# Moving six bias additions from GpSimd to VectorE in the tile loop of an eight-core decoder step

## The chip, the cores and the metric

The kernel runs on the 8 cores of one Trainium2 chip, four on each die. All cores run the same program on their own share of the tokens, with no exchange between them. The metric is the device time of the slowest core, in microseconds (us). Each core has a matrix engine (PE, TensorE), whose weight loads are told apart as PEld, a vector engine (DVE, VectorE), an activation engine (ACT, ScalarE), a general engine (POOL, GpSimd) and a sync engine (SP, SyncE) that mostly issues transfers. Each engine works through its own list of instructions in order, and engines meet only at semaphores.

## The reference, cut to what matters

The reference is one decoder layer for a prompt of 2048 tokens and eight single sample tokens: a normed input, a large input projection, a matrix-memory recurrence (mLSTM) beside a gated chunk MLP, an output projection, and a gated channel mixer. What the change touches is the projection of keys, values and gates for all tokens that come before a core's own 256. With a per-token factor `rstd` (one over the root mean square of the token), a per-channel gain and a per-channel shift, it is

```
h    = rmsnorm(x, g_norm1) * (1 + sc1) + sh1
proj = h @ w_in                    # q, k, v, o, i, f, u, s
```

so that `proj = rstd * (x @ (gain * w_in)) + sh1 @ w_in`. The last term is the same for every token. The kernel calls it `bias`: a row of 1028 numbers for values and keys (four heads of 128 values and a column of ones, and 512 keys) and eight more for the gates. The values are later weighted by gate factors, and a product of keys and weighted values over all earlier tokens gives the matrix memory with which the core's own tokens start.

## The kernel before, in words

**Tiles.** The prompt is cut into 16 tiles of 128 tokens, rotated so that tiles 0 to 13 (`NP` = 14) are those before a core's own and tiles 14 and 15 are its own. For each tile `t` PE computes 1038 columns in three PSUM banks, as three products of fp32 halves (`tile_product`, L1584 to L1592): 8 steps of 3 windows of 3 matmuls, 72 in all. Tiles alternate between two sets of three banks. PE starts tile `t` when tiles up to `t-2` have been stored (`kv_evac`, L1638) and `xp_lo` of tile `t` is there (L1643).

**ACT in tile t** makes the high half `xp_hi` of tile `t+1` (L708). It may start when tile `t-1` is done on PE, since it writes the buffer that this tile read. After it ACT issues the load of tile `t+3` (L712 to L714), which waits until both halves of tile `t+1` exist. In program order, the next tile's `x_hi` stands behind that wait.

**DVE in tile t** runs, in this order: `x_lo(t+1)` (L1048), the low half of the next tile; up to three `mod_cols` (L1032), each two multiply-and-sum passes over 128x1024, which compute the modulation numbers that the later stages need; and `store_tile(t)` (L1050 to L1072), which takes the three banks of tile `t`, multiplies by `rstd` and writes `kv`. In tile 12 two small steps (`neg`, `own_row`) stand between. In tile 13 a chain of small steps (`own_tokens`) makes the core's own input, and behind `store_tile(13)` the gate chain starts, whose result `lf` PE needs in the middle of tile 14 (L1620 to L1624).

**The bias** is complete on DVE only during tile 6. So the first six tiles (`LATE` = 6) are stored without it, and later tiles add it while they are stored:

```
if t < LATE:
    ins = tsc(out, ps, r, None, ALU.mult)
else:
    ins = stt(out=out, in0=ps, scalar=r, in1=bias[:, b0:b0 + p1 - p0], op0=ALU.mult, op1=ALU.add)
```

**POOL** computes `rstd` of the token rows (`root`), two rows of tiles per step until tile 8, and issues their loads. In its steps 7 to 12 it adds the bias to `kv` of tiles 0 to 5 (`late_bias`, L515 to L520). These steps wait only for `bias_ready` and for stored tiles, so they are not tied to PE's tiles 7 to 12. The count `late` is awaited once by ACT (L761) and once by DVE (L1211), before the values are weighted in tile 15.

**Order.** Everything is written out by hand: tables say which extra step stands in which tile (`TURN_AT`, `THIN_AT`, `COLS_BESIDE`, `ROWS_BESIDE`). The three modulation columns beside each of the tiles 6 to 12 come from `COLS_BESIDE`. After the tiles come the products of the own tokens in slabs (L1661 to L1663), which PE runs to the end.

Of the kernel before, what the change touches and what calls it, by code (L numbers as in the profile page):

```python
# [22 lines left out]
ALU = mybir.AluOpType  # L23
# [16 lines left out]
KVW = VW + HW  # L40
# [41 lines left out]
LATE = 6  # L82
# [36 lines left out]
def hybrid_step(nc, xT, xr, cT, c_row, xsT, ada, ada_cols, prm_in, kvg, w_in, w_out, w_up, w_down, ws, c0_in, rowc, rows3,  # L119
                valid_in, y_out, ys_out, cn_out, m_out, cs_out, ns_out, ms_out, vs_out):  # L120
    ctx = ExitStack()
    with ctx:
        base, limit = 16896, 229344

        def place(name, shape, dt, at):
            return nc.alloc_sbuf_tensor_at(name, shape, dt, offset=base + at)
# [8 lines left out]
        def new(name, shape, dt=F32):  # L135
            n = 2 if dt == BF16 else 4
            for s in shape:
                n *= s
            return place(name, [P] + shape, dt, take(n))
# [25 lines left out]
        kv = place("kv", [P, NP, KVW], F32, KV)  # L165
# [75 lines left out]
        bias = new("bias", [KVG])  # L241
# [35 lines left out]
        def sem(name):  # L277
            if name not in sems:
                sems[name] = ctx.enter_context(nc.semaphore(name))
            return sems[name]  # L280
# [4 lines left out]
        def each(ap, n=P):  # L285

            return ap.unsqueeze(2).broadcast_to([ap.shape[0], ap.shape[1], n])
# [178 lines left out]
        def _(pool):  # L466
# [8 lines left out]
            def power(done, out, src, width):  # L475
                pool.tensor_tensor(out, src, half[:, 0:width], ALU.pow).then_inc(sem(done), 1)

            def load_rows(n):
                if n >= 2:
                    pool.wait_ge(sem("squared"), n - 1)  # L480
                pool.dma_start(x_rows[n % 2][:, :], xr[ROWS[n]]).then_inc(rows_in(n)[0], 16)
# [26 lines left out]
            def root(n):  # L508

                t = ROWS[n]  # L510
                pool.wait_ge(sem("squared"), n + 1)
                link(pool.tensor_scalar(ms[:, t:t + 1], ss[:, t:t + 1], EPS, None, ALU.add))
                power("rstd", rstd[:, t:t + 1], ms[:, t:t + 1], 1)

            def late_bias(t):  # L515

                if t == 0:
                    pool.wait_ge(sem("bias_ready"), 1)
                pool.wait_ge(sem("kv_evac"), t + 1)
                pool.tensor_tensor(kv[:, t, :], kv[:, t, :], bias[:, 0:KVW], ALU.add).then_inc(sem("late"), 1)  # L520

            for t in range(NP):
                for n in ROWS_BESIDE[t]:
                    root(n)
                    if n + 2 < NT:
                        load_rows(n + 2)
                if t == 2:
                    pool.wait_ge(sem("xs_ms"), 1)
                    power("xs_r", xs_r[:, :], xs_ms[:, :], 1)
                if t in range(7, 7 + LATE):  # L530
                    late_bias(t - 7)

            def chunk_values(c):
                pool.wait_ge(sem("w_x"), c + 1)
# [42 lines left out]
            tt, tsc = pool.tensor_tensor, pool.tensor_scalar  # L577
# [367 lines left out]
        def _(ve):  # L945
            n_chain = [0]

            def link(ins):

                n_chain[0] += 1  # L950
                ins.then_inc(sem("ve_chain"), 1)
                ve.wait_ge(sem("ve_chain"), n_chain[0])

            tt, stt, tsc = ve.tensor_tensor, ve.scalar_tensor_tensor, ve.tensor_scalar
# [66 lines left out]
            def mod_cols(m, rs=(0, 1)):  # L1021

                w, rows, prod = col_slot(m)
                if 0 in rs:
                    ve.wait_ge(*col_in(m))
                if m in (0, COLS_EARLY):
                    ve.wait_ge(sem("c_rows"), 1 if m == 0 else 2)
                if m > 0 and 0 in rs:

                    ve.wait_ge(sem("mod_col"), 2 * m - 1)  # L1030
                for r in rs:
                    stt(out=(prod, w)[r][:, :], in0=w[:, :], scalar=1.0, in1=rows[:, r, :], op0=ALU.mult, op1=ALU.mult,  # L1032
                        accum_out=mod[:, r, COL0 + m:COL0 + m + 1]).then_inc(sem("mod_col"), 1)

            def mod_bias(m0, m1):
                ve.wait_ge(sem("mod_col"), 2 * m1)
                c0, c1 = COL0 + m0, COL0 + m1
                link(tt(mod[:, :, c0:c1], mod[:, :, c0:c1],
                        prm[:, C_BADA + c0:C_BADA + c1].unsqueeze(1).broadcast_to([P, 2, c1 - c0]), ALU.add))

            def x_lo(t, j=None):
                raw_x, hi, lo = xp(t)
                if t >= 3:

                    ve.wait_ge(sem("kv_ps"), t - 1)
                k0, k1 = (0, KT) if j is None else (2 * j, 2 * j + 2)
                ve.wait_ge(*split_of("x_hi", t, k1 - 1))
                tt(lo[:, k0:k1, :], raw_x[:, k0:k1, :], hi[:, k0:k1, :].bitcast(F32), ALU.subtract).then_inc(sem("x_lo"), 1)  # L1048
# [25 lines left out]
            def own_row():  # L1074
                ve.wait_ge(sem("rs_ps"), 1)
                link(ve.tensor_copy(rs_row[:, :], bank[6][:, 0:OWN]))
                ve.sem_inc(sem("rs_read"), 1)
# [10 lines left out]
            def own_tokens():  # L1088
                ve.wait_ge(*xp_in(NP))
                ve.wait_ge(*xp_in(NP + 1))  # L1090
                for k in range(KT):
                    if k >= 2:
                        own_lo(k - 2)
                        ve.wait_ge(sem("own_lo"), k - 1)
                    stt(out=both(h_t[:, k % 2, :]), in0=xp_both[:, :, k, :], scalar=A1[:, 0, k:k + 1], in1=both(rs_row[:, :]),
                        op0=ALU.mult, op1=ALU.mult).then_inc(sem("own_t"), 1)
                for k in (KT - 2, KT - 1):
                    own_lo(k)
# [17 lines left out]
            def sample_input():  # L1116
                link(ve.tensor_copy(h1_hi[:, :, OWN:NX], hs2[:, :, :]))
                tt(h1_lo[:, :, OWN:NX], hs2[:, :, :], h1_hi[:, :, OWN:NX].bitcast(F32), ALU.subtract)\
                    .then_inc(sem("own_s"), 1)
# [13 lines left out]
            def turn_read(i):  # L1133
                kind, n = TURNS[i]
                if kind == "m":
                    mod_read(n)
                elif kind == "s":
                    sample_read(n - N_SH1)
                else:
                    sample_sum()  # L1140
                    sample_mean()
# [21 lines left out]
            def gate_decays(n):  # L1163
                part = slice(0, GO) if n == 1 else slice(GO, NT + 1)
                ve.wait_ge(sem("g_l"), n)
                link(stt(out=lf[:, part, :], in0=G[:, part, H:NG], scalar=0.0, in1=g_l[:, part, :], op0=ALU.min, op1=ALU.subtract))
                if n == 1:
                    link(tt(lf[:, 0:NP, :], lf[:, 0:NP, :], each(valid[:, :], H), ALU.mult))
                ve.sem_inc(sem("lf_ready"), 1)
# [13 lines left out]
            def gate_peak():  # L1183
                ve.wait_ge(sem("gm_ps"), 1)
                ve.tensor_reduce(g_one[0:H, :], bank[7][0:H, 0:P], AX.X, ALU.max).then_inc(sem("g_max"), 1)
# [21 lines left out]
            def weigh(t):  # L1207
# [4 lines left out]
                v = kv[:, t, 0:VW].rearrange("p (h e) -> p h e", h=H)  # L1212
                tt(v, v, each(w_g[:, t, :], PN), ALU.mult).then_inc(sem("vg_dve"), 1)

            cols_done = 0
            for t in range(NT):
                if 0 < t < NT - 1:
                    x_lo(t + 1)
                turns = [TURN_AT[p] for p in TURN_AT if p[0] == t]
                cols = COLS_BESIDE.get(t, 0)  # L1220
                for i in range(max(len(turns), cols)):
                    if i < len(turns):
                        turn_read(turns[i])
                    if i < cols:
                        mod_cols(cols_done)
                        cols_done += 1
                if t == NP - 2:
                    link(tsc(neg[:, :], valid[:, :], 1.0, -MASKED, ALU.subtract, ALU.mult))
                    own_row()
                if t == NP - 1:  # L1230
                    mod_bias(0, COLS_EARLY)
                    own_tokens()
                    sample_input()
                    stt(out=A2[:, :, :], in0=sc2, scalar=1.0,
                        in1=prm[:, C_G2:C_G2 + KT].unsqueeze(1).broadcast_to([P, 2, KT]), op0=ALU.add, op1=ALU.mult)
                if t == NP:
                    gate_decays(1)
                    gate_carry()
                if t == NP + 1:
                    gate_peak()  # L1240
                    split_lo(0)
                    gate_args()
                    for i in WEIGH_DVE:
                        weigh(i)
                store_tile(t)
                if t == NP - 1:
                    gate_logs(1)
# [732 lines left out]
```

## Time and profile before

| what | value |
|---|---|
| runs of the kernel, us | 564.57, 542.28, 554.67 (median 554.67) |
| the profiled execution, us | 541.35 |
| its span on the slowest core (core 5), us | 539.6 |
| spans of the eight cores, us | 532.6 to 539.6 |
| PE busy | 512.6 us, 95% |
| DVE busy | 378.5 us, 70% |
| ACT busy | 214.7 us, 40% |
| POOL busy | 141.7 us, 26% |
| share of the chain that ended last | PE 72%, DVE 9%, issue 7% |

The span runs from the first to the last instruction of a core, and the profiled execution took 1.75 us more than its span. Busy time of PE contains matmuls whose ends are modelled and overlap, so "busy" is not "at its peak". The chain of waits is followed back from the last instruction; its shares say on which engine time would have to be saved. The page's row on the clock that PE was granted says 0.9 or more of full speed in 37 of the 40 slices of the span, 0.7 in the second, 0.8 in the thirteenth, which covers 162 to 175 us, and 0.8 in the last.

### The profile page before, as it was taken

How to read it: one execution, taken by the hardware profiler on the slowest of the kernel's cores; microseconds unless marked ns; L12 is line 12 of the kernel's file. 1: busy time of each engine (PE TensorE's matmuls, PEld its weight loads, DVE VectorE, ACT ScalarE, POOL GpSimd, SP SyncE). 2: the span in 40 equal slices, each digit the busy share in tenths (PEclk: the TensorE clock that was granted, in tenths of full speed). 3: DMA queues.
4: the chain of work that ended last, by engine and by line, in shares of the span. 5: the costliest groups of instructions: out<-in, count | busy, mean ns of one | idle time of the engine just before them, and what ended most of it. 6: DMA issues, size and time to landing. Idle time of an engine off the chain costs nothing.

```text
span 539.6 us, 9719 instructions; the slowest of 8 cores (532.6 to 539.6 us)
## 1 busy us (share of the span) xinstructions
PE 512.6 (95%) x3843; PEld 496.4 (92%) x3843; DVE 378.5 (70%) x749; ACT 214.7 (40%) x344; POOL 141.7 (26%) x189
## 2 busy tenths in 40 slices
PE   7798999999979999989989989999999999999994
PEld 5688887889979999989889989999999999999994
DVE  1445133669999987573489988597777777788972
ACT  2333332223200115251634666464554555445430
POOL 3002123224840010001245959222112111201110
PEclk9799999999998999999999999999999999999998
DMA  7989987377536520265433466556555885348802
GB/s 196 293 255 267 338 291 278 99 251 221 160 108 219 192 79 1 79 196 183 150 118 118 138 176 212 179 172 220 192 168 174 304 307 171 107 150 290 288 1 78
DMA packets 32652, 100.09 MB, mean 185 GB/s; under 512 B 4192, under 2 KB 9568, under 8 KB 31328
## 3 DMA queue, kind: packets, MB, share of 16 engines
q1 hardware_dynamic: 27552, 81.39, 46.6%
q0 software_dynamic: 3184, 11.28, 6.1%
q10 hardware_dynamic: 1872, 6.82, 3.8%
q8 instruction: 30, 0.49, 0.4%
q14 instruction: 14, 0.11, 0.1%
HBM read 97.89 MB, written 1.58 MB: 184 GB/s over the span
## 4 chain that ended last, share of the span: by engine, by line
PE 72%; DVE 9%; issue 7%; SPq 4%; DMA 4%; ACT 3%; POOL 0%; POOLq 0%; DVEq 0%; ACTq 0%
PE banks L1661 14%; PE banks L1662 14%; PE banks L1663 14%; PE banks L1588 8%; PE banks L1589 8%; PE banks L1590 8%; DVE col_prod L1032 3%; SPq L386 3%; DMA xp_both<-xT 2%; PE banks L1542 1%; PE banks L1705 1%; ACT w_hi L807 1%; DMA x_rows<-xr 1%; DMA raw<-w_in 1%; DVE kv L1071 1%
## 5 line engine op out<-in xcount | busy, mean ns | idle before, releaser
L1661 PE MATMUL banks<-h_hi,w_lo 128*128 128x260 f32 (+1 forms) x480 | 136.5, 284 | 0.0
L1148 DVE TENSOR_TENSOR w_lo<-raw,w_hi 128x1024 fp32r<-128x1024 f32 (+1 forms) x92 | 114.0, 1240 | 32.0 <-ACT w_hi L807 31.8
L1662 PE MATMUL banks<-h_lo,w_hi 128*128 128x260 f32 (+1 forms) x480 | 135.5, 282 | 0.0
L1663 PE MATMUL banks<-h_hi,w_hi 128*128 128x260 f32 (+1 forms) x480 | 135.5, 282 | 0.0
L807 ACT ACTIVATE w_hi<-raw 128x1024 fp32r<-128x1024 f32 (+1 forms) x92 | 95.7, 1040 | 92.1 <-PE banks L1663 71.0
L1588 PE MATMUL banks<-kw_hi,xp_lo 128*128 128x346 f32 x360 | 121.0, 336 | 7.6 <-DVE kw_lo L1127 4.3
L1589 PE MATMUL banks<-kw_lo,xp_hi 128*128 128x346 f32 x360 | 117.2, 326 | 0.0
L1590 PE MATMUL banks<-kw_hi,xp_hi 128*128 128x346 f32 x360 | 117.1, 325 | 0.0
L1662 PEld LDWEIGHTS banks<-h_lo,w_hi 128*128 128x128 f32 x480 | 90.5, 189 | 0.0
L1661 PEld LDWEIGHTS banks<-h_hi,w_lo 128*128 128x128 f32 x480 | 90.4, 188 | 0.0
L1663 PEld LDWEIGHTS banks<-h_hi,w_hi 128*128 128x128 f32 x480 | 90.3, 188 | 0.0
L1588 PEld LDWEIGHTS banks<-kw_hi,xp_lo 128*128 128x128 f32 x360 | 69.2, 192 | 14.3 <-issue 13.6
L1589 PEld LDWEIGHTS banks<-kw_lo,xp_hi 128*128 128x128 f32 x360 | 69.6, 193 | 0.6
L1590 PEld LDWEIGHTS banks<-kw_hi,xp_hi 128*128 128x128 f32 x360 | 69.4, 193 | 0.0
L708 ACT ACTIVATE xp_hi<-xp_both 128x1024 fp32r<-128x1024 f32 (+1 forms) x21 | 17.0, 812 | 92.4 <-PE banks L1590 67.4
L673 POOL TENSOR_TENSOR act_lo<-up_b,act_hi 128x258 fp32r<-128x258 f32 x22 | 26.3, 1194 | 96.3 <-ACT act_hi L908 96.3
L1663 PE MATMUL banks<-act_hi,w_hi 128*128 128x258 f32 x176 | 49.9, 283 | 0.0
L1661 PE MATMUL banks<-act_hi,w_lo 128*128 128x258 f32 x176 | 49.7, 282 | 0.0
L1662 PE MATMUL banks<-act_lo,w_hi 128*128 128x258 f32 x176 | 49.6, 282 | 0.0
L1032 DVE SCALAR_TENSOR_TENSOR col_w<-col_w,c_rows 128x1024 f32<-128x1024 f32 x32 | 47.0, 1470 | 0.0
L1032 DVE SCALAR_TENSOR_TENSOR col_prod<-col_w,c_rows 128x1024 f32<-128x1024 f32 x32 | 46.7, 1459 | 0.2 <-DVEq L997 0.2
L1661 PEld LDWEIGHTS banks<-act_hi,w_lo 128*128 128x128 f32 x176 | 33.4, 190 | 0.0
(313 smaller groups left out, 753.5 us busy)
## 6 DMA issues: line engine op xcount, KB each, us to landing
raw<-w_up SPq DMA_DIRECT2D x44, 512.0 KB, 4.3
col_w<-ada_cols SPq DMA_DIRECT2D x32, 512.0 KB, 4.4
ada_w<-ada SPq DMA_DIRECT2D x8, 1024.0 KB, 11.1
x_rows<-xr POOLq DMA_DIRECT2D x16, 512.0 KB, 6.6
raw<-w_in SPq DMA_DIRECT2D x16, 512.0 KB, 4.5
raw<-w_down SPq DMA_DIRECT2D x16, 448.0 KB, 5.9
xp_both<-xT ACTq DMA_DIRECT2D x13, 512.0 KB, 5.8
raw<-w_out SPq DMA_DIRECT2D x8, 512.0 KB, 4.0
```

What stands on the lines that cost most here:

```text
L386: sp.dma_start(kw_raw[:, k, VW:KVW + NG], kvg[k, :, HW:2 * HW + NG]).then_inc(kvw_in(k)[0], 16)
L673: tt(act_lo[:, i, :], up_b[:, i % 2, :], act_hi[:, i, :].bitcast(F32), ALU.subtract).then_inc(sem("act_lo"), 1)
L708: act.activation(hi[:, ks, :], raw_x[:, ks, :], ACT.Copy).then_inc(sem("x_hi"), 1)
L807: act.activation(w_hi[W_SLOT[r]][:, 0:n, :], raw[r % RAW_SLOTS][:, 0:n, :], ACT.Copy).then_inc(sem("hi_done"), 1)
L1032: stt(out=(prod, w)[r][:, :], in0=w[:, :], scalar=1.0, in1=rows[:, r, :], op0=ALU.mult, op1=ALU.mult, accum_out=mod[:, r, COL0 + m:COL0 + ...
L1148: tt(w_lo[W_SLOT[r]][:, 0:n, :], raw[r % RAW_SLOTS][:, 0:n, :], w_hi[W_SLOT[r]][:, 0:n, :].bitcast(F32), ALU.subtract).then_inc(sem("lo_do ...
L1588: mm(win_bank(t, w)[:, 0:WIN], lo[:, k, :], kw_hi[:, k, c], start=k == 0, stop=False)
L1589: mm(win_bank(t, w)[:, 0:WIN], hi[:, k, :], kw_lo[:, k, c], start=False, stop=False)
L1590: ins = mm(win_bank(t, w)[:, 0:WIN], hi[:, k, :], kw_hi[:, k, c], start=False, stop=k == KT - 1)
L1661: mm(out, wlo[:, kw, :], xhi[:, kx, :], start=start and n == 0, stop=False)
L1662: mm(out, whi[:, kw, :], xlo[:, kx, :], start=False, stop=False)
L1663: ins = mm(out, whi[:, kw, :], xhi[:, kx, :], start=False, stop=stop and n == len(ks) - 1)
```

## The change

The function `late_bias` is taken out of POOL's program and put into DVE's. On DVE one addition stands at the end of each of the tiles 7 to 12, between the modulation columns and the store of that tile. It is the same operation on the same 128x1028 fp32 numbers, in place, and it counts up the same semaphore.

```
--- before.py
+++ after.py
@@ -512,13 +512,6 @@
                 link(pool.tensor_scalar(ms[:, t:t + 1], ss[:, t:t + 1], EPS, None, ALU.add))
                 power("rstd", rstd[:, t:t + 1], ms[:, t:t + 1], 1)
 
-            def late_bias(t):
-
-                if t == 0:
-                    pool.wait_ge(sem("bias_ready"), 1)
-                pool.wait_ge(sem("kv_evac"), t + 1)
-                pool.tensor_tensor(kv[:, t, :], kv[:, t, :], bias[:, 0:KVW], ALU.add).then_inc(sem("late"), 1)
-
             for t in range(NP):
                 for n in ROWS_BESIDE[t]:
                     root(n)
@@ -527,8 +520,6 @@
                 if t == 2:
                     pool.wait_ge(sem("xs_ms"), 1)
                     power("xs_r", xs_r[:, :], xs_ms[:, :], 1)
-                if t in range(7, 7 + LATE):
-                    late_bias(t - 7)
 
             def chunk_values(c):
                 pool.wait_ge(sem("w_x"), c + 1)
@@ -1212,6 +1203,10 @@
                 v = kv[:, t, 0:VW].rearrange("p (h e) -> p h e", h=H)
                 tt(v, v, each(w_g[:, t, :], PN), ALU.mult).then_inc(sem("vg_dve"), 1)
 
+            def late_bias(t):
+                ve.wait_ge(sem("kv_evac"), t + 1)
+                tt(kv[:, t, :], kv[:, t, :], bias[:, 0:KVW], ALU.add).then_inc(sem("late"), 1)
+
             cols_done = 0
             for t in range(NT):
                 if 0 < t < NT - 1:
@@ -1224,6 +1219,8 @@
                     if i < cols:
                         mod_cols(cols_done)
                         cols_done += 1
+                if t in range(7, 7 + LATE):
+                    late_bias(t - 7)
                 if t == NP - 2:
                     link(tsc(neg[:, :], valid[:, :], 1.0, -MASKED, ALU.subtract, ALU.mult))
                     own_row()
```

In POOL's list, around its last token rows (`ms` and `rstd` are the steps of `root`), stood before:

```order
L481 DMA x_rows_62<-xr 128x1024
L520 TENSOR_TENSOR kv<-kv,bias 128x1028
L512 TENSOR_SCALAR ms<-ss 128x1
L476 TENSOR_TENSOR rstd<-ms,half 128x1
L512 TENSOR_SCALAR ms<-ss 128x1
L476 TENSOR_TENSOR rstd<-ms,half 128x1
L520 TENSOR_TENSOR kv<-kv,bias 128x1028 x5
L545 DMA wT<-ws 128x512
```

and stands now:

```order
L481 DMA x_rows_62<-xr 128x1024
L512 TENSOR_SCALAR ms<-ss 128x1
L476 TENSOR_TENSOR rstd<-ms,half 128x1
L512 TENSOR_SCALAR ms<-ss 128x1
L476 TENSOR_TENSOR rstd<-ms,half 128x1
L536 DMA wT<-ws 128x512
```

Five of the six additions stood in one row on POOL, with nothing of another kind between them; all six are gone, and the rest is as before.

In DVE's list, from the low half of tile 8 to the first row of the store of tile 7 (`col_w` and `col_prod` are the columns' passes), stood before:

```order
L1048 TENSOR_TENSOR xp_lo_56<-xp_both,xp_hi_54 128x1024
L1032 SCALAR_TENSOR_TENSOR col_prod,mod<-col_w_66,c_rows 128x1024
L1032 SCALAR_TENSOR_TENSOR col_w_66,mod<-col_w_66,c_rows 128x1024
L1032 SCALAR_TENSOR_TENSOR col_prod,mod<-col_w_67,c_rows 128x1024
L1032 SCALAR_TENSOR_TENSOR col_w_67,mod<-col_w_67,c_rows 128x1024
L1032 SCALAR_TENSOR_TENSOR col_prod,mod<-col_w_64,c_rows 128x1024
L1032 SCALAR_TENSOR_TENSOR col_w_64,mod<-col_w_64,c_rows 128x1024
L1071 SCALAR_TENSOR_TENSOR kv<-banks,rstd,bias 128x346 x2
```

and stands now (lines are numbered nine lower):

```order
L1039 TENSOR_TENSOR xp_lo_56<-xp_both,xp_hi_54 128x1024
L1023 SCALAR_TENSOR_TENSOR col_prod,mod<-col_w_66,c_rows 128x1024
L1023 SCALAR_TENSOR_TENSOR col_w_66,mod<-col_w_66,c_rows 128x1024
L1023 SCALAR_TENSOR_TENSOR col_prod,mod<-col_w_67,c_rows 128x1024
L1023 SCALAR_TENSOR_TENSOR col_w_67,mod<-col_w_67,c_rows 128x1024
L1023 SCALAR_TENSOR_TENSOR col_prod,mod<-col_w_64,c_rows 128x1024
L1023 SCALAR_TENSOR_TENSOR col_w_64,mod<-col_w_64,c_rows 128x1024
L1208 TENSOR_TENSOR kv<-kv,bias 128x1028
L1062 SCALAR_TENSOR_TENSOR kv<-banks,rstd,bias 128x346 x2
```

One addition stands ahead of the store; the same holds in tiles 8 to 12.

## Rows read from the trace of the kernel before

**Rows 1.** Waits of PE, core 5: us in total, times, longest us.

```profile
PE banks L1588 <- DVE xp_lo L1048: 3.4, 1, 3.4
```

**Rows 2.** Timeline of ACT, core 5: start us, us, instruction, idle before and releaser.

```profile
133.84 1.06 ACT L708 ACTIVATE xp_hi<-xp_both 128x1024 fp32r<-128x1024 f32 x1 [8.08 <-PE banks L1590]
145.26 1.06 ACT L708 ACTIVATE xp_hi<-xp_both 128x1024 fp32r<-128x1024 f32 x1 [8.09 <-PE banks L1590]
160.49 1.06 ACT L708 ACTIVATE xp_hi<-xp_both 128x1024 fp32r<-128x1024 f32 x1 [14.16 <-DVE xp_lo L1048]
174.70 1.07 ACT L708 ACTIVATE xp_hi<-xp_both 128x1024 fp32r<-128x1024 f32 x1 [13.16 <-PE banks L1590]
```

**Rows 3.** Timeline of DVE, core 5, tiles 7 to 15.

```profile
124.78 1.53 DVE L1071 SCALAR_TENSOR_TENSOR kv<-banks,rstd,bias 128x346 f32<-128x346 f32 x3
...
128.64 3.49 DVE L1032 SCALAR_TENSOR_TENSOR col_w<-col_w,c_rows 128x1024 f32<-128x1024 f32 x1
...
136.65 1.53 DVE L1071 SCALAR_TENSOR_TENSOR kv<-banks,rstd,bias 128x346 f32<-128x346 f32 x3
...
139.37 3.41 DVE L1032 SCALAR_TENSOR_TENSOR col_prod<-col_w,c_rows 128x1024 f32<-128x1024 f32 x1
...
157.23 1.53 DVE L1071 SCALAR_TENSOR_TENSOR kv<-banks,rstd,bias 128x346 f32<-128x346 f32 x3
...
158.81 1.21 DVE L1048 TENSOR_TENSOR xp_lo<-xp_both,xp_hi 128x1024 fp32r<-128x1024 f32 x1
159.94 1.21 DVE L1032 SCALAR_TENSOR_TENSOR col_prod<-col_w,c_rows 128x1024 f32<-128x1024 f32 x1
...
166.82 1.53 DVE L1071 SCALAR_TENSOR_TENSOR kv<-banks,rstd,bias 128x346 f32<-128x346 f32 x3
...
176.41 1.53 DVE L1071 SCALAR_TENSOR_TENSOR kv<-banks,rstd,bias 128x346 f32<-128x346 f32 x3
...
195.66 0.17 DVE L1228 TENSOR_SCALAR neg<-valid 128x14 f32<-128x14 f32 x1
195.87 0.42 DVE L1076 COPY rs_row<-banks 128x256 f32<-128x256 f32 x1
197.49 1.54 DVE L1071 SCALAR_TENSOR_TENSOR kv<-banks,rstd,bias 128x346 f32<-128x346 f32 x3 [1.20 <-PE banks L1590]
...
213.60 0.22 DVE L1168 TENSOR_TENSOR lf<-lf,valid 128x56 f32<-128x56 f32 x1
...
228.28 6.16 DVE L1213 TENSOR_TENSOR kv<-kv,w_g 128x516 f32<-128x516 f32 x10 [0.21 <-DVE s_w L1198]
```

**Rows 4.** Timeline of POOL, core 5, the six additions.

```profile
128.62 2.41 POOL L520 TENSOR_TENSOR kv<-kv,bias 128x1028 f32<-128x1028 f32 x1
...
138.37 16.70 POOL L520 TENSOR_TENSOR kv<-kv,bias 128x1028 f32<-128x1028 f32 x5
```

**Rows 5.** Stretches of PE, core 5: us, busy (count), granted clock, DMA share, GB/s.

```profile
160.00:167.00 7.00, 6.83 (x26) 0.55 0.68 229
```

**Rows 6.** Spans and mean granted clock by core.

```profile
core 0: 539.4 us, clock 0.983
...
core 2: 532.9 us, clock 0.993
...
core 5: 539.6 us, clock 0.980
```

**Rows 7.** Timeline of ACT, core 0, the ends of tiles 8 and 10.

```profile
144.71 1.06 ACT L708 ACTIVATE xp_hi<-xp_both 128x1024 fp32r<-128x1024 f32 x1 [8.08 <-PE banks L1590]
...
174.06 1.06 ACT L708 ACTIVATE xp_hi<-xp_both 128x1024 fp32r<-128x1024 f32 x1 [13.07 <-PE banks L1590]
```

**Rows 8.** Timeline of ACT, core 2, the ends of tiles 8 and 10.

```profile
143.42 1.06 ACT L708 ACTIVATE xp_hi<-xp_both 128x1024 fp32r<-128x1024 f32 x1 [8.08 <-PE banks L1590]
...
170.08 1.06 ACT L708 ACTIVATE xp_hi<-xp_both 128x1024 fp32r<-128x1024 f32 x1 [10.38 <-PE banks L1590]
```

**Rows 9.** Timeline of PE, core 5, the gate sums in tile 14.

```profile
215.85 0.32 PE L1623 MATMUL banks<-lf,after 128*128 128x56 f32 x2
```

More of the change, by code:

```diff
@@ L513, in root @@
                 power("rstd", rstd[:, t:t + 1], ms[:, t:t + 1], 1)
[L515 to L520, printed above, removed]
             for t in range(NP):
@@ L529, in _ @@
                     power("xs_r", xs_r[:, :], xs_ms[:, :], 1)
-                if t in range(7, 7 + LATE):
-                    late_bias(t - 7)
             def chunk_values(c):
@@ L1213, in weigh, with late_bias @@
                 tt(v, v, each(w_g[:, t, :], PN), ALU.mult).then_inc(sem("vg_dve"), 1)
+            def late_bias(t):
+                ve.wait_ge(sem("kv_evac"), t + 1)
+                tt(kv[:, t, :], kv[:, t, :], bias[:, 0:KVW], ALU.add).then_inc(sem("late"), 1)
             cols_done = 0
@@ L1226, in _ @@
                         cols_done += 1
+                if t in range(7, 7 + LATE):
+                    late_bias(t - 7)
                 if t == NP - 2:
```

## The prediction

> **What bounds the kernel now.** Start with the chain of waits of the whole span: it lies on PE for nearly three quarters, so a change away from PE counts only where PE waits. The list of PE's waits between start-up and the last tile shows one that fits the changed place: 3.4 us, once, for DVE's `xp_lo` [rows 1]. To place it, use ACT's timeline as a clock: an `x_hi` that PE released starts at the end of a tile. The ends of tiles 7 and 8 stand at 133.84 and 145.26, so an undisturbed tile takes 11.42 us. The next row was released by DVE instead, and the end of tile 10 stands at 174.70 [rows 2]. Tiles 9 and 10 took 174.70 - 145.26 = 29.44 us instead of 22.84: 6.60 us are lost on PE. Of these 3.4 are the wait, and about 3.2 a lower clock behind it: in the 7 us from 160 the granted clock is 0.55, most of it at the lower of its two levels, 1.2 instead of 2.4 GHz, where PE had just stood idle [rows 5].
>
> Why was `xp_lo` late? On DVE's timeline an `xp_lo` or a column pass of 1024 numbers takes 1.13 to 1.15 us from start to start (158.81 to 159.94), but one pass takes 3.49, at 128.64, and the one at 139.37 takes 3.41 [rows 3]; that and the four behind it are alike. POOL's timeline has its additions there: one at 128.62, five from 138.37 to 155.07, 3.34 each [rows 4]. Each took one pass of DVE with it, and both ended together: 2.2 us of POOL's work and one DVE pass of 1.15 add up to the 3.34, as if one engine stood while the other worked. I read this as the two engines getting in each other's way at SBUF. DVE lost 6 x 2.2 = 13 us in tiles 7 and 8, so its store of tile 8 began at 157.23, 12.0 after PE had finished the tile, and `xp_lo` of tile 10 behind it came too late.
>
> **The change, part by part.**
>
> 1. POOL loses six additions. Nothing waits for them before tile 15, so their absence in itself is worth nothing; the token rows that stood between them only come earlier, and DVE did not wait for those here.
>
> 2. DVE's six long passes become normal. The lag at PE's store of tile 7 would be 2.3 us less, and the other five passes return 11 us in tile 8. PE's wait has no cause left: 3.4 us, and the slow clock behind it 3.2 us, together 6.6 on core 5.
>
> 3. DVE gains six additions of 1028 numbers. The trace does not show this operation on DVE. From below: `xp_lo`, two fp32 inputs in SBUF, 1024 numbers, 1.13 from start to start. In place on `kv`, L1213 takes 6.16 / 10 = 0.62 for 516 numbers, so 1.23 for twice as many [rows 3]. From above, far off: POOL's fastest took 2.41 [rows 4], the slowest DVE pass 3.49. I take 1.15, since the DVE rows with the same operands agree. In all 6.9 us, about half of the 13 us returned.
>
> Is there room for it in each tile? An undisturbed tile costs DVE 176.41 - 166.82 = 9.59 [rows 3], so with the addition 10.74, against PE's 11.42: DVE still gains 0.68 per tile. It enters tile 7 with the store of tile 6 at 124.78, 2.4 behind PE's tile end (133.84 - 11.42 = 122.42). The lag goes 2.4, 1.7, 1.0, 0.4, 0 and stays there. `xp_lo` of the next tile ends 2.7 us behind the start of a store, so PE waits for it only if the lag passes 11.42 - 2.7 = 8.7. That never comes near.
>
> Tile 12 is the tight one: `neg` and `own_row` add 0.63 (195.66 to 196.29), and the store waited 1.20 for PE, until 197.49 [rows 3]. The addition takes 1.15 to 1.23 of that 1.20. If the store slips by some tenths, `lf` slips with it: it ended at 213.82, and PE takes it at 215.85 [rows 3, 9], 2.0 later. No cost; were this cover gone, the slip would cost PE its own length. Weighting in tile 15 waits for `late`, which is complete at about 191 (tile 12's end, shifted), before 228: nothing.
>
> 4. Transfers. The load of tile 12 was issued behind the late `xp_lo`; it now goes out some 11 us earlier, in a stretch that reached it without trouble. SP's column loads are paced by DVE's passes and only spread more evenly. The loads of the slabs are released by PE's tile ends and move with them. I cost this at nothing: the stretch behind keeps its distance to PE.
>
> **The sum.** It is made against the profiled execution, 541.35, of which the span is 539.6. All cores have the wait, but not all lost clock: between the same tile ends core 0 took 29.35 (loss 6.5) [rows 7], core 2 took 26.66 (loss 3.8) [rows 8]. New spans: core 5 539.6 - 6.6 = 533.0, core 0 539.4 - 6.5 = 532.9, core 2 532.9 - 3.8 = 529.1 [rows 6]. The slowest stands at 533.0, and with the 1.75 around it **534.8 us**, 1.2% less. The profiled execution lies below the lowest of the three runs shown (542.28) and 13.3 below their median (554.67). The same program thus varied by more than the gain; a median of runs that vary as these may come out up to 13 above the sum.
>
> **A rule that speaks against it.** Two-input fp32 passes in SBUF run here at 1.13 to 1.15 us for 1024 numbers, all over DVE's timeline [rows 3]. The Trainium skill, Vector Engine (DVE) Microarchitecture Reference, section "Points that are easy to get wrong", says that an `S2S2D2_STT` with two SBUF sources that are not bf16 runs at half throughput. By that rule the addition, if it fell under it, would be 2 x 1.15 = 2.3 us, and the time is that of rival B. The trace disagrees for the same operands, so I give it little.
>
> **The rivals.**
>
> A. Only the wait goes, and the clock falls elsewhere. The clock's drop differs between cores with the same wait (core 2 had none [rows 6, 8]), so when it falls is partly chance, and PE has other waits behind tile 15. Then one lower-clock stretch of 3.2 remains on the slowest core: 534.8 + 3.2 = 538.0.
>
> B. The addition costs about 2.3 on DVE, close to POOL's fastest 2.41 [rows 4], and DVE is the bound. Then DVE's tile is 11.9, the lag grows 0.47 per tile from 2.4 to 5.2 after six, with tile 12's 0.63 5.8. PE needs `lf` with 2.0 to spare, so it waits 3.8 in tile 14, with 3.2 of clock: 7.0 back against 6.6 saved, 541.8. For it: nothing in the rows.
>
> C. The length travels with the operation: the addition takes 3.4 on DVE because of what it touches, not because two engines meet. The point from which the result turns is about 2.25 us per addition, where B breaks even. With 3.4 the lag grows 1.57 per tile: 4.0, 5.5, 7.1, 8.7, and then PE waits 1.6 in each of two tiles (3.2); in tile 12 some 0.6 more; the lag of 8.7 then meets `lf`, 6.7. That is 10.5 of waits and twice 3.2 of clock, 17 in all, less 6.6: 541.35 + 10.3 = 551.7, slower. Against it: DVE passes were long only while POOL was adding, and POOL's first addition took 2.41 where later ones took 3.34.
>
> D. The gain is hidden later: some wait that does not move with PE, such as the first slab loads, takes it up: 541.4. Against it: those loads are released by PE's own tile ends.
>
> E. More is gained: the small losses of clock behind tile 15 on cores 0 and 5 go too. The floor is core 2, almost without loss: 529.1 + 1.75 = 530.9, which is 1.9% less.
>
> That the change does nothing is excluded: both lists show the instructions moved.
>
> **Chances.** Forecast 534.8 (533 to 537) 0.60; A 0.15; B 0.03; C 0.04; D 0.07; E 0.11. Two per cent (10.8 us) is about what a measurement of this kernel can tell from no change. The forecast, A, B and D lie within it. E touches it from below: most of it stays inside, and for faster by over 2% I give 0.09. C is the slower case, with the run-to-run variation 0.05. Same: 0.86. The range goes from E's 530 to 549: above, it takes in A, B and D and most of the 13 us by which the median of runs stood over the profiled one; C is left out.
>
> **What would show it.** All column passes near 1.2 us; no PE wait for `xp_lo` in tile 10; tile ends 11.4 us apart from 7 to 13; six additions of 1.2 us on DVE, 10 to 11 us apart at first and then 11.4; store of tile 12 within 0.3 of PE's tile end; the gate sums in tile 14 without a wait, 6.6 earlier on core 5; clock 1.00 in tiles 9 and 10. The prediction is wrong if an addition takes over 1.8 us, if long passes remain with POOL idle, if PE waits in tile 13 or 14, or if the 6 us are gone again by the first slab.

## The result and the profile after

The changed kernel takes 536.44 us in the median of four runs (535.51 to 537.49). The ratio to the kernel before is 0.9899, with a 95% interval from 0.9865 to 0.9934: about 1% faster, and clear of no change, though less than 2%. The comparison leaves out runs in which one die ran slower; the kernel before's median over all its runs, 548.47, contains such runs, and its lowest is 541.56. The profiled execution of the changed kernel took 537.49 us, with a span of 535.8.

In the tiles the trace of the changed kernel shows what the prediction drew. First ACT's timeline on core 4, now the slowest: start, duration, instruction, idle before it and who ended it. It answers [rows 2].

```profile
133.78 1.06 ACT L699 ACTIVATE xp_hi<-xp_both 128x1024 fp32r<-128x1024 f32 x1 [8.08 <-PE banks L1587]
145.21 1.06 ACT L699 ACTIVATE xp_hi<-xp_both 128x1024 fp32r<-128x1024 f32 x1 [8.08 <-PE banks L1587]
156.63 1.06 ACT L699 ACTIVATE xp_hi<-xp_both 128x1024 fp32r<-128x1024 f32 x1 [10.36 <-PE banks L1587]
168.28 1.06 ACT L699 ACTIVATE xp_hi<-xp_both 128x1024 fp32r<-128x1024 f32 x1 [10.59 <-PE banks L1587]
```

Every row is released by PE. The ends of tiles 7 to 9 are 11.42 us apart. From the end of tile 8 (145.21) to that of tile 10 (168.28) it takes 23.07 us, where core 5 took 29.44 before. Tile 10 is 0.23 longer than the others. That is PE's own work: two small matmuls on `rstd` for the core's own tokens stand in front of it, in the kernel before too.

```profile
156.37 0.38 PE L1570 MATMUL banks<-ident,rstd 128*128 128x128 f32 x2
```

DVE's timeline on the same core answers [rows 3]:

```profile
124.72 1.53 DVE L1062 SCALAR_TENSOR_TENSOR kv<-banks,rstd,bias 128x346 f32<-128x346 f32 x3
...
128.58 1.22 DVE L1023 SCALAR_TENSOR_TENSOR col_w<-col_w,c_rows 128x1024 f32<-128x1024 f32 x1
...
134.31 1.23 DVE L1208 TENSOR_TENSOR kv<-kv,bias 128x1028 f32<-128x1028 f32 x1
135.45 1.53 DVE L1062 SCALAR_TENSOR_TENSOR kv<-banks,rstd,bias 128x346 f32<-128x346 f32 x3
...
146.18 1.53 DVE L1062 SCALAR_TENSOR_TENSOR kv<-banks,rstd,bias 128x346 f32<-128x346 f32 x3
...
156.91 1.54 DVE L1062 SCALAR_TENSOR_TENSOR kv<-banks,rstd,bias 128x346 f32<-128x346 f32 x3
...
191.24 1.54 DVE L1062 SCALAR_TENSOR_TENSOR kv<-banks,rstd,bias 128x346 f32<-128x346 f32 x3 [0.23 <-PE banks L1587]
```

The pass that took 3.49 us takes 1.22, and the addition takes 1.14 from start to start (134.31 to 135.45). The stores of tiles 7, 8 and 9 start 1.7, 1.0 and 0.3 behind PE's tile ends. The store of tile 12 still waits 0.23 for PE.

So between these tile ends the cores gained 3.6 to 6.4 us: every core now takes 23.07 or 23.08, where core 2 took 26.66 and core 5 29.44. Yet the slowest core's span fell from 539.6 to 535.8 only. PE's waits on core 4, in total, times and longest us:

```profile
PE banks L1585 <- DVE kw_lo L1118: 4.3, 4, 2.8
PE banks L1689 <- DVEq L1160: 2.3, 1, 2.3
```

The wait for `xp_lo` of tile 10 is gone. The second row is a wait behind tile 15, for the logarithms of the own tokens' gates. It stood in the kernel before too, on core 5 as

```profile
PE banks L1692 <- DVEq L1169: 1.7, 1, 1.7
```

Core 4 behind it, in stretches of PE (length, busy, count, granted clock, DMA share, GB/s):

```profile
230.00:240.00 10.00, 7.71 (x48) 0.75 0.94 327
240.00:250.00 10.00, 10.00 (x82) 0.91 0.27 81
```

Against full clock these 20 us lose about 10 x 0.25 + 10 x 0.09 = 3.4 us. The cores of the changed kernel, span and mean granted clock, answer [rows 6]:

```profile
core 1: 534.8 us, clock 0.983
core 2: 529.4 us, clock 0.994
...
core 4: 535.8 us, clock 0.980
core 5: 527.5 us, clock 0.993
```

Core 5, the slowest before, is the fastest now.

### The profile page after: what moved, and what is told of

It reads as the page before. It is cut to its first block, busy times and chain, and to the rows that moved or that the text cites. A ratio compares the mean times of both kernels' runs of the same rounds, so it can differ in the third digit from the quotient of the medians.

```text
span 535.8 us, 9718 instructions; the slowest of 8 cores (527.5 to 535.8 us)
## 1 busy us (share of the span) xinstructions
PE 511.3 (95%) x3843; PEld 494.9 (92%) x3843; DVE 372.3 (69%) x755; ACT 214.8 (40%) x344; POOL 125.7 (23%) x183
## 4 chain that ended last, share of the span: by engine, by line
PE 69%; DVE 12%; DMA 8%; issue 5%; ACT 4%; SPq 1%; POOL 1%; POOLq 0%; DVEq 0%; ACTq 0%
PE banks L1585 10%; PE banks L1658 10%; PE banks L1659 10%; PE banks L1660 10%; PE banks L1587 10%; PE banks L1586 10%; DVE w_lo L1139 4%; DMA xp_both<-xT 2%; DMA raw<-w_down 2%; DMA ada_w<-ada 2%; PE banks L1539 2%; ACT w_hi L798 2%; PE banks L1702 2%; DVE col_w L1023 1%; DMA raw<-w_in 1%
## 5 line engine op out<-in xcount | busy, mean ns | idle before, releaser
L1585 PE MATMUL banks<-kw_hi,xp_lo 128*128 128x346 f32 x360 | 119.8, 333 | 4.3 <-DVE kw_lo L1118 4.3
L1587 PE MATMUL banks<-kw_hi,xp_hi 128*128 128x346 f32 x360 | 115.8, 322 | 0.0
L1586 PE MATMUL banks<-kw_lo,xp_hi 128*128 128x346 f32 x360 | 115.8, 322 | 0.0
L1585 PEld LDWEIGHTS banks<-kw_hi,xp_lo 128*128 128x128 f32 x360 | 68.1, 189 | 10.7 <-issue 10.0
L1587 PEld LDWEIGHTS banks<-kw_hi,xp_hi 128*128 128x128 f32 x360 | 68.2, 189 | 0.0
L1023 DVE SCALAR_TENSOR_TENSOR col_w<-col_w,c_rows 128x1024 f32<-128x1024 f32 x32 | 40.5, 1266 | 0.0
L1023 DVE SCALAR_TENSOR_TENSOR col_prod<-col_w,c_rows 128x1024 f32<-128x1024 f32 x32 | 40.3, 1258 | 0.2 <-DVEq L988 0.2
```

Of the source, the lines that this page charges most:

```text
L1585: mm(win_bank(t, w)[:, 0:WIN], lo[:, k, :], kw_hi[:, k, c], start=k == 0, stop=False)
L1586: mm(win_bank(t, w)[:, 0:WIN], hi[:, k, :], kw_lo[:, k, c], start=False, stop=False)
L1587: ins = mm(win_bank(t, w)[:, 0:WIN], hi[:, k, :], kw_hi[:, k, c], start=False, stop=k == KT - 1)
```

## Experiments

The experiments ran on several chips, each time with the kernel before beside them, so their ratios to it are what is compared. Where a time is put on the first chip's scale, it is the ratio times 541.9 us (536.44 / 0.9899).

**1. Is there room for the additions on VectorE?** The additions shrink to four columns.

```
-                tt(kv[:, t, :], kv[:, t, :], bias[:, 0:KVW], ALU.add).then_inc(sem("late"), 1)
+                tt(kv[:, t, 0:4], kv[:, t, 0:4], bias[:, 0:4], ALU.add).then_inc(sem("late"), 1)
```

> The changed kernel, but each of the six additions on VectorE covers 4 columns instead of 1028, so the first six tiles miss nearly all of their bias. Theory R (the additions have room in each tile: VectorE's tile costs 10.7 us against PE's 11.4): same time as the changed kernel, 536.4 within 1.6, tile ends 11.42 apart as there. Rival (the additions on VectorE cost time on the path): 2 to 6 us faster than the changed kernel, 530 to 534.

Measured: a ratio of 0.9898 to the kernel before (0.9854 to 0.9942), against 0.9899 of the changed kernel. The median was 538.72 on a chip on which the kernel before also stood higher. Tile ends were 11.42 apart, with the same 0.2 at tile 10. So the 6.9 us of additions cost nothing that shows in the tile ends or in the ratio, whose interval leaves 2.4 us to either side; the rival falls.

**2. Six additions on GpSimd, one per tile.** The kernel before, with a wait in front of each.

```
                 if t == 0:
                     pool.wait_ge(sem("bias_ready"), 1)
+                pool.wait_ge(sem("kv_ps"), t + 7)
                 pool.wait_ge(sem("kv_evac"), t + 1)
```

> The kernel before, but GpSimd's addition of tile t waits until PE has finished tile t+6, so one falls into each of the tiles 7 to 12. Theory S (an addition on GpSimd and a two-input pass on VectorE hold each other up, 2.2 us each time): six VectorE passes of about 3.4 us, one per tile; VectorE's tile costs 11.8 against 11.42, its lag grows from 2.4 to about 5.2 at the store of tile 12, PE does not wait for xp_lo in tile 10, but waits about 3.2 us for the gate logs in tile 14, with up to 3.2 of lower clock behind: 538 to 542. Rival P (the harm lies only in the five additions in a row): no wait in tile 14, 535 to 537.

Measured: ratio 1.0001 (0.9972 to 1.0031), median 545.06; by the ratio this is 542.0 on the first chip's scale, the upper end of what was expected. The rows of DVE, of POOL and of PE's waits:

```profile
144.04 3.42 DVE L1033 SCALAR_TENSOR_TENSOR col_prod<-col_w,c_rows 128x1024 f32<-128x1024 f32 x1
...
161.47 3.42 DVE L1033 SCALAR_TENSOR_TENSOR col_w<-col_w,c_rows 128x1024 f32<-128x1024 f32 x1
```

```profile
161.35 2.46 POOL L521 TENSOR_TENSOR kv<-kv,bias 128x1028 f32<-128x1028 f32 x1 [8.20 <-PE banks L1591]
```

```profile
PE banks L1624 <- DVEq L1170: 2.9, 1, 2.9
```

Each addition, wherever it fell, stretched one DVE pass to 3.4 or 3.5. The wait for tile 10 was gone and one for the gate sums in tile 14 had come, 2.9 us on the slowest core where 3.2 was expected. The store of tile 12 started at 201.13, 5.3 behind PE's tile end of 195.87 (expected: 5.2). Spreading did not help: rival P falls, and the total of 13 us that DVE loses is what matters.

**3. Two passes per tile on VectorE.**

```
-                tt(kv[:, t, :], kv[:, t, :], bias[:, 0:KVW], ALU.add).then_inc(sem("late"), 1)
+                tt(kv[:, t, :], kv[:, t, :], bias[:, 0:KVW], ALU.add).then_inc(sem("late1"), 1)
+                ve.wait_ge(sem("late1"), t + 1)
+                tt(kv[:, t, :], kv[:, t, :], kv[:, t, :], ALU.max).then_inc(sem("late"), 1)
```

> The changed kernel with a second pass of the same shape behind each addition on VectorE (the maximum of the tile with itself, which changes nothing). Theory R (room 0.7 us per tile, then 2.0 us in front of the gate sums): each pair costs about 2.35 us, the lag grows 0.5 per tile from 2.4 to about 6 at tile 12, PE waits about 4 us in tile 14 and may lose up to 3.2 of clock: 540 to 543.5. Rival (VectorE has much more slack than the sum says): 536.4 within 1.6.

Measured: ratio 1.0014 (0.9986 to 1.0041), median 545.20, on the first chip's scale 542.7. DVE's rows of one pair, from the addition to the store, and PE's wait for the gate sums of tile 14, both on the slowest core:

```profile
139.65 1.22 DVE L1208 TENSOR_TENSOR kv<-kv,bias 128x1028 f32<-128x1028 f32 x1
140.90 1.23 DVE L1210 TENSOR_TENSOR kv<-kv 128x1028 f32<-128x1028 f32 x1
142.05 1.53 DVE L1062 SCALAR_TENSOR_TENSOR kv<-banks,rstd,bias 128x346 f32<-128x346 f32 x3
```

```profile
PE banks L1622 <- DVEq L1160: 3.7, 1, 3.7
```

The wait is 3.7 on seven cores and 4.1 on one, where 4 was expected. A pair takes 2.40 us (139.65 to 142.05). At this price per tile the whole gain is spent, as the prediction's point of 2.25 said. VectorE's room is real, and small: one addition per tile fits, two don't.

**4. Additions on VectorE, and GpSimd busy again.** POOL runs six passes of the old shape at the old places; their output is overwritten by later stores. DVE's new waits keep that order; on its timeline none of them holds up a store.

```
+            def late_dummy(t):
+                if t == 0:
+                    pool.wait_ge(sem("bias_ready"), 1)
+                pool.wait_ge(sem("kv_evac"), 7)
+                pool.tensor_tensor(kv[:, t + 8, :], kv[:, 6, :], bias[:, 0:KVW], ALU.add).then_inc(sem("dummy"), 1)
...
+                if t in range(7, 7 + LATE):
+                    late_dummy(t - 7)
...
+                if 8 <= t < 8 + LATE:
+                    ve.wait_ge(sem("dummy"), t - 7)
```

> The changed kernel, and GpSimd again runs six passes of 128x1028 with two inputs, at the places where its additions stood, into tiles that are stored later. Theory S (sharing of the two engines): six VectorE passes of about 3.4 us again, the store of tile 8 some 14 us behind PE, a PE wait of about 5.5 us for xp_lo in tile 10 and up to 3.2 of lower clock: 542 to 546. Rival C (the length belonged to the addition's own data, not to the meeting of the engines): VectorE's passes stay at 1.2, 536.4 within 1.6.

Measured: ratio 1.0086 (1.0057 to 1.0115), median 549.14, on the first chip's scale 546.6, a little over what was expected. DVE's rows, then PE's waits:

```profile
130.35 3.49 DVE L1031 SCALAR_TENSOR_TENSOR col_w<-col_w,c_rows 128x1024 f32<-128x1024 f32 x1
...
141.09 3.32 DVE L1047 TENSOR_TENSOR xp_lo<-xp_both,xp_hi 128x1024 fp32r<-128x1024 f32 x1
144.33 3.43 DVE L1031 SCALAR_TENSOR_TENSOR col_prod<-col_w,c_rows 128x1024 f32<-128x1024 f32 x1
```

```profile
PE banks L1595 <- DVE xp_lo L1047: 5.6, 1, 5.6
```

The stretching came back with POOL's passes, though DVE's additions were the same as in the changed kernel, and it hit the two-input passes that DVE had in hand, `xp_lo` and columns, which touch neither `kv` nor `bias`. On the slowest core the additions themselves took 1.2, as in the changed kernel. This shows the cause: not the additions or their data, but the meeting of the two engines. Rival C falls. One cost was missed beforehand: behind the wait of 5.6 came another at the gate sums, 2.4 on the slowest core and 1.0 to 2.7 on all eight.

**5. GpSimd's pass with one input.** As experiment 4, with another operation:

```
-                pool.tensor_tensor(kv[:, t + 8, :], kv[:, 6, :], bias[:, 0:KVW], ALU.add).then_inc(sem("dummy"), 1)
+                pool.tensor_scalar(kv[:, t + 8, :], kv[:, 6, :], 1.0, None, ALU.add).then_inc(sem("dummy"), 1)
```

> As the kernel with six extra passes on GpSimd, but each reads one tensor and adds a constant. If any pass of GpSimd on the same memory holds up VectorE's two-input passes, VectorE's passes that meet one are stretched by as much as this pass lasts alone (under 2.2 us, since it reads half as much), and PE's wait in tile 10 lies between 0 and 5.6 us. If it takes two inputs on GpSimd, VectorE's passes stay at 1.2 and PE does not wait in tile 10.

Measured, in a single execution: 538.86 us, no wait of PE in tile 10, and one of 0.6 at the gate sums of tile 14. POOL's rows and DVE's:

```profile
130.13 2.87 POOL L519 TENSOR_SCALAR kv<-kv 128x1028 f32<-128x1028 f32 x1
...
139.69 15.90 POOL L519 TENSOR_SCALAR kv<-kv 128x1028 f32<-128x1028 f32 x5
```

```profile
140.66 2.05 DVE L1031 SCALAR_TENSOR_TENSOR col_prod<-col_w,c_rows 128x1024 f32<-128x1024 f32 x1
...
142.64 1.22 DVE L1031 SCALAR_TENSOR_TENSOR col_w<-col_w,c_rows 128x1024 f32<-128x1024 f32 x1
...
143.79 2.05 DVE L1031 SCALAR_TENSOR_TENSOR col_prod<-col_w,c_rows 128x1024 f32<-128x1024 f32 x1
...
152.02 1.53 DVE L1072 SCALAR_TENSOR_TENSOR kv<-banks,rstd,bias 128x346 f32<-128x346 f32 x3
```

Beside the five passes every second DVE pass is stretched, by 0.83 us, where a two-input pass of POOL cost 2.2. So a pass of POOL with one input still holds DVE up, but far less: the alternative that it takes two inputs falls. The other one stands in that the stretch is under 2.2 and PE's wait in tile 10 within its range. Whether 0.83 is what such a pass lasts alone no row shows, since each ran beside DVE's passes. The last row is the store of tile 8, beside POOL's passes too, with its usual 1.53.

**6. All six additions in tile 7.**

```
-                if t in range(7, 7 + LATE):
-                    late_bias(t - 7)
+                if t == 7:
+                    for u in range(LATE):
+                        late_bias(u)
```

> The changed kernel with all six additions on VectorE in tile 7 instead of one in each of the tiles 7 to 12. Theory R: VectorE's lag at the store of tile 7 is 7.5 us (2.4 + 6.9 - 1.8), under the 8.7 from which PE waits, and falls by 1.8 per tile: no wait of PE in tiles 8 to 14, tile ends 11.42 apart, 536.4 within 1.6. Rival (the spread over six tiles is what matters): PE waits in tile 9.

Measured, in a single execution: 537.62 us, tile ends 11.42 apart (tile 10 again 0.2 late), no wait of PE in tiles 8 to 14. DVE's rows:

```profile
138.49 6.93 DVE L1208 TENSOR_TENSOR kv<-kv,bias 128x1028 f32<-128x1028 f32 x6
145.34 1.54 DVE L1062 SCALAR_TENSOR_TENSOR kv<-banks,rstd,bias 128x346 f32<-128x346 f32 x3
```

The store of tile 7 started 7.4 behind PE's tile end of 137.96 (7.5 expected), under the 8.7 from which PE waits. So it did not matter here that DVE's additions stood in one tile: the lag stayed under 8.7 and drained before tile 13.

**7 and 8. Why did another core become the slowest?** Theory K: the wait behind tile 15 and the lower clock that follows. First one exchange on ACT, on the changed kernel and on the kernel before.

```
             split_hi(1)
-            split_hi(2)
             gate_log(2, slice(GO, NT + 1))
+            split_hi(2)
```

> The changed kernel, with one exchange in ScalarE's list behind the tiles: the logarithms of the own gates now stand in front of the split of the third slab, which waits for its transfer. Theory K (what makes one core the slowest after the change is PE's wait of 0 to 2.5 us for these gates, and the lower clock of up to 3.4 us behind it on some cores): PE's wait for the gates is gone on every core, the granted clock in the 20 us behind tile 15 is near 1.00, and the slowest core gains 2 to 5 us: 531.5 to 534.5. Rival (the wait is hidden by the third slab's transfer, or the clock falls elsewhere): 536.4 within 1.6.

> The kernel before with the same exchange in ScalarE's list alone. If the two losses are independent, it gains about what the exchange gains on the changed kernel, 2 to 5 us against the kernel before: 537 to 540, with PE's wait of 3.4 us for xp_lo in tile 10 still there. If they are not (the slowest core is set by the wait in tile 10 and its clock alone), 541.5 within 1.5.

Measured: 0.9884 (0.9852 to 0.9916) on the changed kernel and 0.9979 (0.9953 to 1.0006) on the kernel before. Neither can be told from its starting point, the gains of 2 to 5 us did not come, and PE's wait was still there, on the slowest core of the first of the two kernels:

```profile
PE banks L1689 <- DVEq L1160: 1.7, 1, 1.7
```

DVE's timeline on the same core shows why:

```profile
235.87 1.22 DVE L1139 TENSOR_TENSOR w_lo<-raw,w_hi 128x1024 fp32r<-128x1024 f32 x1 [2.39 <-ACT w_hi L798]
237.01 0.16 DVE L1157 SCALAR_TENSOR_TENSOR lf<-G,g_l 128x8 f32<-128x8 f32 x1
```

ACT had the logarithms ready at 234.1, but on DVE the same third slab stood in front of the step that takes them. The edit was half of one, and said nothing on K.

**9. The exchange on both engines.** The edit of experiment 7, and on DVE:

```
             split_lo(1)
-            split_lo(2)
             gate_decays(2)
+            split_lo(2)
```

> The changed kernel with the exchange on ScalarE and its counterpart on VectorE: there, too, the own gates' step now stands in front of the low half of the third slab, which still held it up in the kernel with the exchange on ScalarE alone. Theory K: PE's wait of 0.2 to 2.5 us for the gate sums behind tile 15 is 0.3 us at most on every core, the granted clock from 230 to 250 us is 0.97 or more on every core, and the slowest core gains 2 to 4 us against the changed kernel: a ratio to it of 0.993 to 0.996, a time of 532 to 535. Rival (the third slab is needed at once behind it and takes the wait over, or the clock falls elsewhere): within 1 us of the changed kernel.

**10. The changed kernel beside it, on the same chip.**

> The changed kernel once more, unaltered, beside the kernel before on one chip, so that its ratio stands beside those of the other kernels of this call. Expected from the first comparison: ratio 0.990, between 0.987 and 0.993; every core without a wait for xp_lo in tile 10.

Measured: the changed kernel again 0.9902 (0.9875 to 0.9930), and with both exchanges 0.9834 (0.9795 to 0.9873), median 535.22 against 538.94. The quotient is 0.9834 / 0.9902 = 0.993, at the edge of the expected range, and the two intervals just don't overlap. The time itself, 535.22, lies a little over the expected 532 to 535. The spans of the kernel with both exchanges, and the stretches behind tile 15 on its slowest core:

```profile
core 0: 531.1 us, clock 0.995
...
core 5: 527.7 us, clock 0.993
core 6: 532.9 us, clock 0.991
```

```profile
220.00:240.00 20.00, 20.00 (x156) 1.00 0.49 146
240.00:260.00 20.00, 19.16 (x164) 1.00 0.70 237
```

PE's wait for the gate sums is in no core's list, and the clock is 1.00 from 220 to 260 on all eight. In the unaltered changed kernel beside it seven cores waited 0.3 to 2.5 us there, and four of the five that waited 1.6 or more also show a lower clock behind. Theory K holds, for the wait and the lower clock taken together: the spans are 527.7 to 532.9 where they were 528.0 to 537.1. This kernel beats both, by 1.7% and 0.7%.

## Why the prediction was right and where it was wrong

**The step that failed is the last: what the forecast was called.** The sum gave 534.8, 1.2% less than its base. The prediction then set two per cent as "about what a measurement of this kernel can tell from no change", put 0.86 on "same" and 0.09 on "faster". The comparison's interval is 0.35% to either side and excludes no change, and so did the second one. The gain is real, and it was called none. The three times of the kernel before that were at hand, 4% apart, were taken for the measurement's resolution; eight cores within one execution, and two executions at 541.35 and 542.28, were the better sign. A deterministic wait on all eight cores should have carried the call.

**Which core is the slowest: a term mis-sized.** The sum gave each core its own loss back and took what remained as that core's own. For core 5 it gave 533.0; it came to 527.5. Core 4, by the same working 532.6 - 5.4 = 527.2, came to 535.8. The losses of clock at the start and behind tile 15 belong to an execution, not to a core: in the four runs of the changed kernel the slowest was core 4, core 3, core 0 and core 3. At the start the two cores changed places. Stretches of PE, core 5 before, then core 4 after:

```profile
0.00:20.00 20.00, 13.63 (x79) 0.90 0.80 218
20.00:40.00 20.00, 18.75 (x129) 0.93 0.92 281
```

```profile
0.00:20.00 20.00, 12.72 (x75) 0.91 0.79 221
20.00:40.00 20.00, 19.01 (x135) 0.92 0.94 280
```

Core 4 before and core 5 after have 1.00 in both stretches, and core 4's tile 7 ended at 133.78 where it had ended at 130.44. The slowest of eight is nearer to "the floor plus one or two losses" than to any core's remainder. The 2.8 us of span that were missing (535.8 against 533.0) are of rival A's kind: it was priced at 3.2 us over the forecast, and the median lies 1.6 over it. How it divides between the start and the place behind tile 15 is not shown; experiment 9 shows that the second place alone is worth 0.7%. Rival A deserved more than 0.15, and this place could have been named: PE waited 1.7 us there in the trace of before, and core 5's clock fell to 0.83 from 240 to 250 us. So that 536.44 lies within the 533 to 537 of the forecast is in part luck: the saving in the tiles was sized right, the core that would be the slowest was not.

**A small misreading.** The 6.60 us called lost in tiles 9 and 10 hold 0.23 of PE's own work in front of tile 10, which stays. The change could return 6.4 on core 5, and 6.4 came.

**What held.** The cause of the late `xp_lo`: shown by experiment 4. The price of an addition on DVE: 1.14 where 1.15 was taken. The lag 2.4, 1.7, 1.0, 0.4, 0: measured 2.4, 1.7, 1.0, 0.3, 0. The cover in tile 12: 0.23 of wait left; the gate sums in tile 14 without a wait. PE's room, 8.7 us in the tiles and 2.0 in front of the gate sums, predicted the waits of experiments 2, 3 and 6 and the first wait of experiment 4 within 0.3 us; the second wait of experiment 4 it should have given too. The turning point of 2.25 per addition: experiment 3, at 2.40, stands at 1.0014.

**Rivals.** B's price came true once the addition was doubled: 541.8 forecast, 1.0008 of the sum's base, and a ratio of 1.0014 measured. The Trainium skill's rule on two SBUF sources that are not bf16 (Vector Engine (DVE) Microarchitecture Reference, "Points that are easy to get wrong") did not show as a longer time here: the addition, a `TENSOR_TENSOR`, took 1.14 us for 1028 numbers, and the column passes, `SCALAR_TENSOR_TENSOR` with two fp32 sources in SBUF, took 1.15 for 1024. C and D did not come about. E, the gain behind tile 15, was to be had only by another edit.

That passes of GpSimd and VectorE hold each other up is what the rows and experiments 2, 4 and 5 show; that it happens at SBUF they do not show by themselves. The Trainium skill, GPSIMD Engine Reference, section "Specifications", says that GpSimd shares its SBUF interfaces with VectorE, with contention for VectorE instructions that have two SBUF inputs; the trace agrees for such passes, 1.15 us alone and 3.4 beside a two-input pass of GpSimd. Whether DVE's stores from PSUM are free of it stays open: none ran beside a two-input pass of GpSimd, and beside the one-input passes of experiment 5 the store of tile 8 kept its 1.5 us on all eight cores.

## What to carry to other kernels

An addition on an idle engine is not free if it holds up the passes of a busy one: cost it by the other engine's rows that overlap it, 2.2 us of VectorE for each here, against 1.14 for doing it on VectorE itself. For an engine that runs beside PE, write down its lag tile by tile, its room per tile and the lag at which PE waits; this small sum was good to 0.3 us here, except where one wait hid a second. And when a step is moved ahead of a wait, follow it through every engine that hands it on: the exchange on one engine gave nothing that could be told, on two 0.7%.

## What the hardware showed that was not expected

The stretch depends on GpSimd's pass: 2.2 us of VectorE per two-input pass of 1028 numbers, 0.83 for a one-input pass of the same size (experiment 5), although beside VectorE's work such passes hardly last less on GpSimd (15.90 us for five, against 16.70). Experiment 5 changed the operation together with the number of inputs, so it is not shown that the inputs alone make the difference. And it works both ways. In the changed kernel POOL's step on a single number per partition, usually 0.22 us, took 2.26 on core 4 beside VectorE's passes:

```profile
137.21 2.26 POOL L512 TENSOR_SCALAR ms<-ss 128x1 f32<-128x1 f32 x1 [0.36 <-ACT junk L712]
```

It took 2.25 or 2.26 on six of the eight cores, 1.38 and 1.17 on the other two. VectorE's passes at that time kept their 1.2 us.
